# Sums and low parts of the FFN weight units, moved from VectorE to GpSimd

## The edit

The functions `total`, `low` and `after` move, otherwise unchanged, from VectorE's program to GpSimd's. GpSimd runs them in one loop over all units, and all calls of `after` and `low` between VectorE's operations go. The waits and the semaphores are the same, and ScalarE keeps the high parts. GpSimd's program had nothing in the FFN stages before.

```diff
@@ VectorE's program @@
         def dve_(dve):
-            def total(i):
...
-            def low(i):
...
-            def after(i):
-                total(i + NU)
-                low(i + NU - 1)
-
             def silu(n, x):
...
             gate_std(0, U11, 0)
             gate_std(1, U12, 1)
-            for i in range(2):
-                low(i)
             gate_std(2, U21, 2)
-            for i in range(2, 4):
-                low(i)
...
-                if i in D_END:
-                    after(D_END.index(i))
             for g in range(1, NG):
                 u, b, i = ffn_base(g), 2 * (g - 1), w_of(g)
-                after(i + EV_P1)
-                after(i + EV_P5)
...
                 dve.tensor_tensor(part2(TT, U21), part2(TT, U21), pset(2), ALU.add).then_inc(s_ev, 1)
-                after(i + EV_P4)
                 dve.wait_ge(s_ev, at0["s_ev"] + ev(b, "c21"))
...
                 for j in range(1, ND):
                     residual(g, j)
-                    if j in D_END:
-                        after(i + 7 + D_END.index(j))
@@ GpSimd's program @@
         def pool_(pool):
-            pass
+            def total(i):
+                if i >= NW:
+                    return
+                kind, g, x = w_unit(i)
+                if kind == "down" or x in QUARTER:
+                    return
+                pool.wait_ge(u_in, at0["u_in"] + w_used(i - NU))
+                pool.wait_ge(w_raw, at0["w_raw"] + 16 * (w_load(i) + 1))
+                us = VU[i % NU][:, :].rearrange("p (k c) -> p k c", k=4)
+                sp2 = SP2[:, :].rearrange("p (k c) -> p k c", k=4)
+                if x == EV_P5:
+                    op = pool.tensor_tensor(us, quarter((1, 0)), quarter((1, 1)), ALU.add)
...
+                op.then_inc(w_sum, 1)
+
+            def low(i):
+                if i >= NW:
+                    return
+                kind, g, x = w_unit(i)
+                pool.wait_ge(w_hi, at0["w_hi"] + i + 1)
+                hi, lo = VH[i % NU][:, :].bitcast(F32), VL[i % NU][:, :]
+                if kind == "down":
+                    by = lambda v: v.rearrange("p (f c) -> p f c", f=2)
+                    op = pool.tensor_tensor(by(lo), down_cols(x), by(hi), ALU.subtract)
...
+                else:
+                    op = pool.tensor_tensor(lo, (SP2 if x == EV_P6 else VU[i % NU])[:, :], hi, ALU.subtract)
+                op.then_inc(w_lo, 1)
+
+            def after(i):
+                total(i + NU)
+                low(i + NU - 1)
+
+            for i in range(NU - 1):
+                low(i)
+            for i in range(NW):
+                after(i)
...
+    ffn0_pe, ffn0_act, ffn0_dve, ffn0_pool, ffn0_load, ffn0_done = ffn("ffn0", B_FFN0, 0)
...
         out0_pool(pool)
+        ffn0_pool(pool)
         s8_pool(pool)
...
         s9_pool(pool)
+        ffn1_pool(pool)
```

More of the change, by code:

```diff
@@ L1888, in dve_ @@
                 dve.tensor_tensor(part2(HS, U12), part2(HS, U21), pset(2), ALU.add).then_inc(s_ev, 1)
-                after(i + EV_P6)
                 dve.wait_ge(u_in, at0["u_in"] + u + EV_P2 + 1)
                 dve.tensor_tensor(part2(HS, U11), pset(0), r_half(0).rearrange("p (c w) -> p c w", c=2), ALU.mult).then_inc(s_ev, 1)
-                after(i + EV_P2)
                 dve.wait_ge(u_in, at0["u_in"] + u + EV_P7 + 1)
@@ L1895, in dve_ @@
                 dve.tensor_tensor(part2(HS, U21), part2(HS, U12), pset(3), ALU.add).then_inc(s_ev, 1)
-                after(i + EV_P7)
                 dve.wait_ge(s_ev, at0["s_ev"] + ev(b, "u3"))
@@ L1911, in dve_ @@
                 dve.tensor_tensor(part2(HS, U12), part2(HS, U12), pset(1), ALU.subtract).then_inc(s_ev, 1)
-                after(i + EV_P3)
                 dve.wait_ge(s_ev, at0["s_ev"] + ev(b, "c12"))
@@ L1980, in pool_ @@
         def pool_(pool):
-            pass
+            def total(i):
[10 more added lines that the diff above has]
+                    op = pool.tensor_tensor(us, quarter((1, 0)), quarter((1, 1)), ALU.add)
+                elif x == EV_P6:
+                    pool.wait_ge(w_sum, at0["w_sum"] + w_sums(i - 1))
+                    op = pool.tensor_tensor(sp2, VU[(i - 1) % NU][:, :].rearrange("p (k c) -> p k c", k=4), quarter((0, 0)),
+                                           ALU.subtract)
+                elif x == EV_P7:
+                    op = pool.tensor_tensor(us, quarter((0, 0)), quarter((1, 0)), ALU.subtract)
+                else:
+                    pool.wait_ge(w_sum, at0["w_sum"] + w_sums(i) - 2)
+                    op = pool.tensor_tensor(us, sp2, quarter((0, 1)), ALU.subtract)
+                op.then_inc(w_sum, 1)
@@ new lines, in low @@
+            def low(i):
[7 more added lines that the diff above has]
+                    op = pool.tensor_tensor(by(lo), down_cols(x), by(hi), ALU.subtract)
+                elif x in QUARTER:
+                    by = lambda v: v.rearrange("p (k c) -> p k c", k=4)
+                    op = pool.tensor_tensor(by(lo), quarter(QUARTER[x]), by(hi), ALU.subtract)
+                else:
+                    op = pool.tensor_tensor(lo, (SP2 if x == EV_P6 else VU[i % NU])[:, :], hi, ALU.subtract)
+                op.then_inc(w_lo, 1)
@@ L1983, in ffn @@
+            def after(i):
[5 more added lines that the diff above has]
+                after(i)
         FREED[n0 + 2] = FREED[n0 + 3] = (u_in, at0["u_in"] + ffn_base(NG - 1) + 7 + EV_P7 + 1)
         FREED[n0 + 4] = (u_in, at0["u_in"] + ffn_base(NG - 1) + 14 + ND)
-        return pe_, act_, dve_, load, done
+        return pe_, act_, dve_, pool_, load, done
     P_LOW = (6, 7, 8, 9, 12, 13, 15)
@@ L2016, in build @@
     NB8P = 3
-    ffn0_pe, ffn0_act, ffn0_dve, ffn0_load, ffn0_done = ffn("ffn0", B_FFN0, 0)
+    ffn0_pe, ffn0_act, ffn0_dve, ffn0_pool, ffn0_load, ffn0_done = ffn("ffn0", B_FFN0, 0)
     def s8_pe(pe):
@@ L2846, in y_turn @@
             mm.then_inc(y_in[bank], 1)
-    ffn1_pe, ffn1_act, ffn1_dve, ffn1_load, ffn1_done = ffn("ffn1", B_FFN1, 1)
+    ffn1_pe, ffn1_act, ffn1_dve, ffn1_pool, ffn1_load, ffn1_done = ffn("ffn1", B_FFN1, 1)
     def y_take(eng, copy, m, part):
```

## What the kernel has to compute

```python
def rmsnorm(x, g):
    xf = x.astype(jnp.float32)
    y = xf * lax.rsqrt(jnp.mean(xf * xf, axis=-1, keepdims=True) + EPS)
    return (y * g.astype(jnp.float32)).astype(x.dtype)

def swiglu_block(x, g, w_gate, w_up, w_down):
    h = rmsnorm(x, g)
    return x + (jax.nn.silu(h @ w_gate) * (h @ w_up)) @ w_down
...
        if l % 2 == 0:
            ...
        else:
            ...
        yp = swiglu_block(yp, norm_ffn[l], w_ffn_gate[l], w_ffn_up[l], w_ffn_down[l])
        ys = swiglu_block(ys, norm_ffn[l], w_ffn_gate[l], w_ffn_up[l], w_ffn_down[l])
```

## The kernel as it stood

| | before |
|---|---|
| time, median of 3 runs | 2810.79 us (2809.59 to 2812.18) |
| profiled execution: time, span | 2809.76 us, 2808.0 us |
| TensorE matmul (PE) busy | 2743.2 us, 98% |
| VectorE (DVE) busy | 1738.7 us, 62% |
| ScalarE (ACT) busy | 946.0 us, 34% |
| GpSimd (POOL) busy | 118.5 us, 4% |
| chain that ended last, by engine | PE 87%, DVE 8%, ACT 3%, DMA 1% |
| one group, 580 to 647 us (67 us): busy | PE 66.27, DVE 47.13, ACT 17.12, POOL 0.00 us |
| granted TensorE clock, mean | 0.998 |

### Profiler output for the unedited kernel

How to read it: one execution, slowest core, us unless ns; L and a number is a source line. 1 busy time by engine, 2 the same in 40 slices (tenths; PEclk the granted TensorE clock), 3 DMA queues, 4 the chain that set the end, 5 groups by cost and what they waited for, 6 DMA issues and landing times.

```text
span 2808.0 us, 54662 instructions
## 1 busy us (share of the span) xinstructions
PE 2743.2 (98%) x23577; PEld 2616.8 (93%) x23577; DVE 1738.7 (62%) x2858; ACT 946.0 (34%) x1690; POOL 118.5 (4%) x220
## 2 busy tenths in 40 slices
PE   7999999999999999999998999999999999999998
PEld 7999999999999999999997777778999999999998
DVE  5755537767766676755512566666377666766666
ACT  5544513222222222422223555554232222222222
POOL 1010000000000000000011111110000000000000
PEclk9999999999999999999999999999999999999999
DMA  5120220111111111232356776863101111111112
GB/s 199 46 69 18 92 78 16 46 46 46 46 46 46 46 46 46 85 112 83 94 176 206 245 249 223 272 239 125 60 16 46 46 46 46 46 46 46 53 54 79
DMA packets 126381, 254.53 MB, mean 91 GB/s; under 512 B 7617, under 2 KB 88725, under 8 KB 125632
## 3 DMA queue, kind: packets, MB, share of 16 engines
q1 hardware_dynamic: 112944, 189.26, 20.5%
q0 software_dynamic: 11888, 57.25, 5.9%
q10 hardware_dynamic: 1312, 4.52, 0.5%
HBM read 222.98 MB, written 28.02 MB: 89 GB/s over the span
## 4 chain that ended last, share of the span: by engine, by line
PE 87%; DVE 8%; ACT 3%; DMA 1%; issue 1%; SPq 0%; ACTq 0%; POOL 0%; DVEq 0%; POOLq 0%
PE psum L1573 25%; PE psum L1623 18%; PE psum L483 14%; PE psum L224 10%; PE psum L1549 3%; PE psum L2437 3%; PE psum L2494 2%; PE psum L2412 2%; PE psum L2452 2%; PE psum L2465 1%; PE psum L2518 1%; DVE ffn_lo L1796 1%; ACT h_hi L267 1%; PE psum L592 1%; DVE ffn_tanh L1932 1%
## 5 line engine op out<-in xcount | busy, mean ns | idle before, releaser
L1802 DVE TENSOR_TENSOR x_res<-x_res,psum 128x544 f32<-128x544 f32 x352 | 252.3, 721 | 173.1 <-PE psum L1623 169.9
L483 PE MATMUL psum<-w_hi,h_hi 128*128 128x256 f32 (+1 forms) x1152 | 327.2, 284 | 1.0 <-ACT qkv_tok L2067 1.0
L483 PE MATMUL psum<-w_hi,h_lo 128*128 128x256 f32 (+1 forms) x1152 | 323.6, 281 | 0.0
L483 PE MATMUL psum<-w_lo,h_hi 128*128 128x256 f32 (+1 forms) x1152 | 323.0, 280 | 0.0
L1623 PE MATMUL psum<-ffn_hi,ffn_unit_hi 128*128 128x272 f32 x1408 | 293.4, 290 | 19.0 <-DVE ffn_lo L1796 14.4
L1623 PE MATMUL psum<-ffn_lo,ffn_unit_hi 128*128 128x272 f32 x1408 | 291.3, 288 | 0.0
L1623 PE MATMUL psum<-ffn_hi,ffn_unit_lo 128*128 128x272 f32 x1408 | 291.0, 288 | 0.0
L1573 PE MATMUL psum<-h_hi,ffn_unit_lo 128*128 128x272 f32 x1280 | 265.1, 288 | 0.0
L1573 PE MATMUL psum<-h_lo,ffn_unit_hi 128*128 128x272 f32 x1280 | 264.7, 288 | 0.0
L1573 PE MATMUL psum<-h_hi,ffn_unit_hi 128*128 128x272 f32 x1280 | 264.5, 288 | 0.0
L1623 PEld LDWEIGHTS psum<-ffn_hi,ffn_unit_hi 128*128 128x128 f32 x1408 | 220.0, 188 | 24.2 <-issue 18.2
(11 more groups left out here) (385 smaller groups left out, 5304.4 us busy)
## 6 DMA issues: line engine op xcount, KB each, us to landing
cache_tile<-in_cache_k SPq DMA_DIRECT2D x64, 512.0 KB, 7.6
cache_tile<-in_cache_v SPq DMA_DIRECT2D x64, 512.0 KB, 11.6
w_raw<-in_w_ffn_gate SPq DMA_DIRECT2D x22, 1024.0 KB, 5.1
w_raw<-in_w_ffn_up SPq DMA_DIRECT2D x22, 1024.0 KB, 5.1
w_raw<-in_w_ffn_down SPq DMA_DIRECT2D x22, 1024.0 KB, 4.9
w_raw<-in_w_in_att SPq DMA_DIRECT2D x12, 1024.0 KB, 7.1
w_raw<-in_w_in_rec SPq DMA_DIRECT2D x10, 1024.0 KB, 5.1
park_x<-x_res POOLq DMA_DIRECT2D x2, 4368.0 KB, 13.3
```

What stands on the lines that cost most here:

```text
L483: mm = pe.matmul(PS[0:n, bank, 0:BW], st[:, k, w:w + n], mv[slot][:, k * BW:(k + 1) * BW], start=(k == 0 and x == 0) if used is None else ...
L1802: dve.tensor_tensor(x, x, pset(dset(g, i)), ALU.add).then_inc(s_res, 1)
```

## Expected

TensorE was taken to bound both FFN stretches. Of a gain of at most 12 us (20 x 0.60 us), half was taken as lost to blocking by GpSimd, and a little more to late weight loads: 2808 us, range 2797 to 2822.

## On the chip

The edit cost 4.3% of the run time.

The changed kernel takes 2930.06 us (median of 4 runs, 2927.77 to 2932.45) against 2810.19 us in the same comparison: a ratio of 1.0426, 95% interval 1.0411 to 1.0441. It is about 120 us slower, which is 6 us in each of the 20 groups of the two layers that have the seven-product form.

A forecast was written before the change was run, and what follows sets the result against it.

The forecast's parts named there:

- The step that TensorE bounds the FFN, with its largest wait, 14.4 us, at the start of the down projections: Both FFN stretches: TensorE's work nearly back to back; 20 waits of 0.72 us for the hidden units' low part; gain bound 12 us.
- The step that nothing else on VectorE holds TensorE for long, so that most of the moved work is off the path: FFN: apart from the 14.4 us wait, VectorE holds TensorE little, so most work taken off VectorE does not set the end.
- The step that GpSimd needs 1.1 to 1.2 us for one operation and the units stay fed: GpSimd, 512 columns: 26 operations take about 30 us of a group's 67 us; units are made some four ahead.
- The step that, if one blocks the other, VectorE loses up to about 1 us: Ahead of the fourth product's sum, before the down projection: a block by GpSimd's low parts mostly gives back the 0.60 us.
- the slow side: Strongest way to slower: two blocks per down-projection chain, 1.2 us net, 12 us more, about 2823 us; chance of slower 0.27.

## Looking back

### Why the prediction was wrong

The forecast was 2808 us (2797 to 2822), no real change; measured were 2930.06 us.

**The main cause.** VectorE's operations with two inputs in SBUF and GpSimd's operations that read SBUF hold each other up. With the unit operations on GpSimd, VectorE's gate operations took up to 1.8 us in place of 0.72 us, the last sum of the gate product came late for TensorE in all 20 groups (70.1 us of waits), and in 19 of the 20 TensorE's clock fell to 1.2 GHz for a stretch behind the wait (41.7 us more busy time over the kernel). Shown: with GpSimd's operations replaced by constant fills, which only write and last longer, these waits were gone and the kernel took 2797.87 us; with GpSimd idle and the chain delayed by six extra VectorE operations it took 2931.80 us.

**The step that TensorE bounds the FFN, with its largest wait, 14.4 us, at the start of the down projections: right.** Taking the low part of a unit out of that chain was forecast to gain at most 12 us, as 20 x 0.60 us (the rows give 0.61 us from start to start). With the fills in GpSimd's place the kernel gained 12.15 us (2810.02 - 2797.87), 10.7 us of it in that wait.

**The step that nothing else on VectorE holds TensorE for long, so that most of the moved work is off the path: this step failed.** It read the waits that there were, not the slack of the chains that had none. In the kernel before, the last sum of the gate product ended 23.45 us after the group's start, and TensorE's work ahead of the product that wants its banks ended at 24.13 us: 0.68 us of slack. After the change the sum ended at 27.43 us, and TensorE waited 3.35 us. The stretch from the fourth-last sum of that product to the start of the last sum shows why:

| | that stretch, us |
|---|---|
| kernel before (three unit operations of about 0.6 us in it) | 7.65 |
| GpSimd only writes (none in it, but 1.31 us of waiting for ScalarE's tanh) | 7.49 |
| changed kernel (no wait for tanh, six operations held up) | 11.63 |

Taking the unit operations out gained 0.16 us there, because VectorE then stood waiting for ScalarE's tanh; being held up added 5.52 us, of which the 1.31 us of idle time absorbed a part (7.49 - 1.31 + 5.52 = 11.70, measured 11.63).

**The step that GpSimd needs 1.1 to 1.2 us for one operation and the units stay fed: nearly right.** It was 1.29 us unhindered and 1.3 to 1.55 us in the groups' means, and no wait of TensorE in the FFN names GpSimd or a weight load.

**The step that, if one blocks the other, VectorE loses up to about 1 us: the size for one operation was right, the count was not.** One full block cost 0.95 to 1.10 us. The forecast looked for one or two of them, in the chain ahead of the down projection only. There the wait went from 14.4 to 22.1 us with the unit's low part taken out; with the fills, and so without blocks, it was 3.7 us. In the gate projection six operations stood against GpSimd's work, five of them for their full length.

**What was missing from the slow side:** it stopped at 2823 us, for it had no waits at the gate product, 70.1 us, and no term for the clock. TensorE's extra busy time was 41.7 of 119.5 us. Not all of it need be the clock: with the low parts alone on GpSimd, 20 shorter waits at the full clock came with 4.7 us more busy time.

The Trainium skill ("SBUF — State Buffer", "Who interferes with whom") states that a VectorE instruction with two SBUF inputs contends with a GpSimd instruction that reads SBUF, not with one that only writes it, and that one with at most one SBUF input does not, outside VectorE's 2-port modes. The trace agrees on all three: 1.8 us against reading operations, 0.72 us against fills, 0.71 us with an input in PSUM beside GpSimd at work. The forecast had cited the rule and then given it too little weight: every operation that it applies to should have been counted.

### What to carry to other kernels

Before elementwise work goes to an idle GpSimd, list VectorE's operations whose inputs are both in SBUF and that can run beside it, charge each about what a block cost here (1 us, against 1.29 us of GpSimd's operation), and hold the sum against the slack of every chain that TensorE depends on, also of those that show no wait. Work on an engine that is not the bottleneck is free only as long as it leaves the others alone. Here sums alone cost 22 us, low parts alone 37 us, both together 120 us; the loss grew faster than the work moved, as the slack is used up once and the clock falls only behind the longer waits. For the price of a wait of TensorE, count what the clock takes behind it too.

### What the runs showed of the hardware

- Taking turns costs less than the sum of the two operations: a pair took 1.75 us, where GpSimd's operation takes 1.29 us and VectorE's 0.72 us alone. If VectorE holds GpSimd up for its whole 0.72 us, GpSimd holds VectorE up for about 1.03 us of its 1.29 us (1.75 - 0.72). This split is an estimate, not measured by itself.
- A GpSimd fill of 128x512 took 0.53 us and did not slow VectorE; a two-input operation of that size took 1.29 us, 1.9 times VectorE's 0.69 us.
- Waits of TensorE of about 3.5 us, once in a group, brought a stretch at 1.2 GHz in 19 of 20 groups, 3.3 us long in one and 6.9 us in the next; behind one wait of 3.50 us the clock stayed at its upper level. Waits of about 4.0 us with GpSimd idle brought the lower level too. TensorE's busy time rose by 41.7 us with 70.1 us of these waits and by 42.1 us with 79.4 us, so between 3.5 and 4.0 us the cost did not grow with the length of the wait. Waits of 1.35 us on average left the clock up.
